# Prompt attention: the causal mask added to the diagonal blocks in PSUM by VectorE, instead of by a product of TensorE

**Trace summary.** One profiled execution on the slowest core, in us unless ns is written; L12 is line 12 of the kernel. 1 busy time (PEld: TensorE's weight loads), 2 busy tenths in 40 slices (PEclk: granted clock), 3 DMA queues, 4 the chain that ended last, 5 costly groups with the idle time before them and its releaser, 6 DMA issues. The chain is left out here.

```text
span 3926.9 us, 77668 instructions
## 1 busy us (share of the span) xinstructions
PE 3688.6 (94%) x30503; PEld 2633.3 (67%) x30503; DVE 2123.7 (54%) x4035; ACT 1288.3 (33%) x2888; POOL 1077.5 (27%) x1173
## 2 busy tenths in 40 slices
PE   7999999999969999989996998888799999999999
PEld 4555666655546666656664887778687786886774
DVE  5443333325656666556666777777554353453452
ACT  3422111004545555446554444444211110120110
POOL 2015535310000000055640101010453452552540
PEclk9999999999989999989997999999899999999999
DMA  3013332332351120031211111110333232322221
GB/s 114 27 44 114 110 92 91 108 119 77 106 123 33 33 66 28 12 81 50 64 49 42 36 40 54 40 38 28 123 117 108 86 103 92 102 93 96 84 81 38
DMA packets 280206, 288.58 MB, mean 73 GB/s; under 512 B 59067, under 2 KB 241561, under 8 KB 276390
## 3 DMA queue, kind: packets, MB, share of 16 engines
q1 hardware_dynamic: 265190, 266.70, 22.5%
q0 software_dynamic: 9904, 15.86, 1.4%
q10 hardware_dynamic: 4752, 1.05, 0.1%
HBM read 218.05 MB, written 65.49 MB: 72 GB/s over the span
## 5 line engine op out<-in xcount | busy, mean ns | idle before, releaser
L1597 PE MATMUL a_S<-a_kh,a_qh 96*128 96x512 f32 (+3 forms) x640 | 292.6, 542 | 13.4 <-DMA a_kh<-kT 13.4
L2001 PE MATMUL s_kn<-s_wuk,s_ckT 128*128 128x512 f32 x528 | 282.9, 617 | 0.0
L1712 DVE TENSOR_REDUCE a_mx<-a_S 128x1 f32<-128x512 f32 (+3 forms) x320 | 192.3, 607 | 123.4 <-PE a_S L1597 77.0
L3302 PE MATMUL m_bk<-hT,m_ws 128*128 128x256 f32 (+1 forms) x1056 | 257.1, 386 | 0.0
L1676 ACT ACTIVATE a_pr<-a_S,a_nm 128x512 f32<-128x512 f32 (+3 forms) x320 | 195.9, 621 | 130.6 <-DVE a_nm L1717 130.2
L3335 PE MATMUL m_bk<-m_wo,m_macc 128*128 128x512 f32 (+1 forms) x544 | 234.3, 592 | 0.0
L374 PE MATMUL z_acc<-hT,z_wg 128*128 128x424 f32 (+1 forms) x640 | 230.6, 520 | 0.7 <-ACT z_xa L763 0.7
L2132 DVE TENSOR_REDUCE s_ssk<-s_sq 128x32 f32<-128x2048 f32 (+1 forms) x72 | 151.6, 2106 | 142.4 <-ACT s_sq L2073 141.5
L1610 PEld LDWEIGHTS a_tb<-ident,a_pr 128*128 128x128 f32 x1088 | 129.1, 142 | 143.0 <-issue 104.7
L3302 PEld LDWEIGHTS m_bk<-hT,m_ws 128*128 128x128 f32 x1056 | 200.6, 190 | 36.2 <-issue 1.4
L1610 PE MATMUL a_tb<-ident,a_pr 128*128 128x128 f32 x1088 | 178.0, 279 | 17.0 <-DVE a_prT L1661 10.0
(11 more groups left out here) (637 smaller groups left out, 8194.9 us busy)
## 6 DMA issues: line engine op xcount, KB each, us to landing
z_wg<-in_w_in SPq DMA_DIRECT2D x27, 1024.0 KB, 6.2
mw<-in_w_in SPq DMA_DIRECT2D x24, 1024.0 KB, 7.6
m_wg<-in_w_in SPq DMA_DIRECT2D x24, 1024.0 KB, 5.3
s_ck<-in_cache_ckv SPq DMA_DIRECT2D x256, 64.0 KB, 1.8
zT<-z_st SPq DMA_DIRECT2D x40, 352.0 KB, 6.1
ra<-zT SPq DMA_DIRECT2D x48, 256.5 KB, 3.3
m_xy<-in_x_prompt SPq DMA_DIRECT2D x16, 512.0 KB, 4.4
out_y_p<-m_xy SPq DMA_DIRECT2D x16, 512.0 KB, 2.9
```

The source lines that it names most:

```text
L1597: last = nc.tensor.matmul(S[:, x, 0:cols], qh[:, h % 3, i * P:(i + 1) * P], kh[:, h % 3, c * W:c * W + cols], start=True, stop=not diag)
L1712: nc.vector.reduce_max(mx[:, m % 2, x:x + 1], S[:, x, 0:cols], AX.X).then_inc(chunk_max, 1)
L2001: nc.tensor.matmul(kn[n % 3][:], ckT[:, r, q], wuk[:], start=True, stop=True).then_inc(kn_done, 1)
L3302: last = mm(dst, lhs[:, q], rhs[:, q], start=(q == 0), stop=(q == HK - 1))
```

**Timings so far.**

- median of 3 runs: 3927.92 us (3927.61 to 3935.4)
- the profiled execution's own time: 3928.59 us
- its span: 3926.9 us
- busy over the span: PE, DVE, ACT: 94%, 54%, 33%
- the attention phase: first and last score product (L1597): 1117.2 and 1650.1 us
- 1250 to 1350 us: PE, DVE, ACT busy: 97.78, 61.68, 54.33 us
- the same stretch: granted TensorE clock: 0.98
- L1600, 128 mask products: busy, mean: 28.3 us, 221 ns
- idle of PE before the transposes (L1610): 17.0 us, 10.0 of it until DVE's copy L1661

**Task.**

```python
def mla_prompt_attn(q, k, v):
    B, T, H, _ = q.shape
    nb = T // Q_BLOCK                       # 16 blocks of 128 queries
    ...
    def one_block(args):
        qi, bi = args
        s = jnp.einsum('bqhd,bkhd->bhqk', qi, k).astype(F32) * SCALE
        qpos = bi * Q_BLOCK + jnp.arange(Q_BLOCK)
        s = jnp.where(kpos[None, :] <= qpos[:, None], s, -jnp.inf)
        pr = jax.nn.softmax(s, axis=-1).astype(v.dtype)
        return jnp.einsum('bhqk,bkhd->bqhd', pr, v)
```

**Patch.** The score product closes its accumulation in every chunk, and the product with the identity is gone. VectorE adds the mask (f32 now, 128x128 in SBUF) in place to the last 128 columns of the diagonal chunk in PSUM, and waits for that addition by a new semaphore before it takes the chunk's maximum. Each of the 64 slots has two diagonal chunks, so 128 products go and 128 additions come. The bf16 identity and its copy in the setup are gone.

```diff
-    identb, causal = masks
+    causal = masks
...
-        gate_ready, gated = p.sem("gtr"), p.sem("gtd")
+        gate_ready, gated, masked = p.sem("gtr"), p.sem("gtd"), p.sem("msk")
...
                     cols = width(i, c)
-                    diag = c == i // 4
                     last = nc.tensor.matmul(S[:, x, 0:cols], qh[:, h % 3, i * P:(i + 1) * P], kh[:, h % 3, c * W:c * W + cols],
-                                            start=True, stop=not diag)
-                    if diag:
-                        last = nc.tensor.matmul(S[:, x, cols - P:cols], identb[:], causal[:], start=False, stop=True)
+                                            start=True, stop=True)
                     last.then_inc(qk_done, 1)
...
                     v.wait_ge(qk_done, NC * m + x + 1)
+                    if c == i // 4:
+                        nc.vector.tensor_tensor(S[:, x, cols - P:cols], S[:, x, cols - P:cols], causal[:], ALU.add).then_inc(masked, 1)
+                        v.wait_ge(masked, 2 * m + r + 1)
                     nc.vector.reduce_max(mx[:, m % 2, x:x + 1], S[:, x, 0:cols], AX.X).then_inc(chunk_max, 1)
...
-        identb = ctx.enter_context(nc.sbuf_tensor("identb", [P, P], BF16))
-        causal = ctx.enter_context(nc.sbuf_tensor("causal", [P, P], BF16))
+        causal = ctx.enter_context(nc.sbuf_tensor("causal", [P, P], F32))
...
-                g.tensor_copy(identb[:], ident[:])
```

More of the change, by code:

```diff
@@ L3558, in build @@
             prep_phase(nc, A, O, hT, ident, zT, qT, kT, v_d, wa_d, pw)
-        prompt_attention_phase(nc, A, ident, (identb, causal), zT, qT, kT, v_d, ocT)
+        prompt_attention_phase(nc, A, ident, causal, zT, qT, kT, v_d, ocT)
         mw = Shared(nc, ctx, "mw", (KD + 4) * 2 * P)
```

**Predicted.** The prediction took TensorE, busy 97.8 us of 100, to bound the attention phase. Even slots gaining 6.7 us and odd slots together nearly nothing made about 6 us less: 3922 us, range 3913 to 3934.

**After the run.** Run time stayed within half a per cent, up by 0.16%.

The kernel after the change takes 3937.9 us (median of 20 runs, 3932.63 to 3945.08), the kernel before, run beside it, 3933.45 us (20 runs, 3926.86 to 3939.89). The ratio is 1.0016, with a 95% interval from 1.001 to 1.0022: slower, clear of noise, and on the other side of the forecast. The two medians differ by 4.5 us; the ratio stands for 6.3 us (3.9 to 8.7). The time lies above the forecast's range, which ended at 3934 us, though the slowdown is one of under 0.2%, to which the forecast gave a chance of 0.42. The median of before in this comparison is itself 5.5 us above the three runs shown earlier, so the forecast is best read as a difference: about -6 us forecast, +4.5 to +6 us measured.

A forecast was written before the change was run, and what follows sets the result against it.

The forecast's parts named there:

- What TensorE gets back: Mask products leaving TensorE in the attention phase: 0.15 us per big row, 0.06 per small, at most 13.4 us in all.
- The length of the addition: VectorE's mask addition of 128 columns: estimated at 0.29 us each, 37 us in all, which its idle 38% can hold.
- the longer chain: From the big row's last scores to its maximum, exponentials and what ScalarE does behind them: grows by about 0.27 us.
- Which odd slots wait: Odd slots: t = 0, 1 lose 0.27 us, t = 2, 3 about 0.1, t from 4 gain 0.15 to 0.2; together nearly nothing.
- even slots keep their 0.21 us: Even slots, where VectorE has the first copy and more value products stand ahead: 32 x 0.21 = 6.7 us gained.
- The way to slower that was named: Additions delay VectorE's copies; transposes wait in most slots, each losing 0.2 to 0.3 us: near 3940 us; slower by over 0.2%: 0.20.

**Why the prediction was wrong.**

The forecast was about 6 us less for the whole kernel; it was slower instead, 3937.9 against 3933.45 us (ratio 1.0016). The main cause: the addition of the mask to the big row stands in the chain from the last scores of a slot through the maximum and the exponentials to the copies that the next transposes wait for, and in at least 25 of the 64 slots this chain, not TensorE, ends last. With the big row's mask alone moved to VectorE the kernel is 0.31% slower than before; with the small row's alone it doesn't differ (ratio 0.9995, 0.9986 to 1.0004); with no mask at all it takes 3923.49 us, 0.24% less, and its attention phase 15.7 us less than after the change. More load on VectorE than the mask brings (48.8 us against 37.3), but behind the maximum, adds 0.32 us to 15 slots where the mask's additions add 2.84.

In the prediction's own terms, over the attention phase of 541.83 us that became 548.71 (one profiled execution of each): the even slots were to give 6.7 us and gave 1.9, and without the chance named below they would have cost 0.6; the odd slots were to add up to nearly nothing and cost 5.4; and the start of the phase, up to the third slot's products with the values, had no term and cost 3.35.

Point by point. Slot m, counted from 0, has t = (m div 2) mod 8, so that t = 7 comes last in each pass of 16 slots and t = 0 first:

- **What TensorE gets back was sized too high.** The prediction took the distance from the mask product's start to the next start as its price: 0.15 us for a big row and 0.06 us for a small one, 0.21 us a slot. A slot that TensorE limits gained 0.12 us (8.35 to 8.23, 7.70 to 7.58). The size for the small row was right (with its mask alone moved, such a slot gained 0.06 us); that for the big row was not: from the last scores to the values' products it is 1.01 us before and 0.96 after, so its mask product had cost 0.05 us. The whole gain is thus at most 64 x 0.12 = 7.7 us, not 13.4, and the forecast of 32 even slots at 0.21 us would have been 3.8 us even if all had kept their gain. The Trainium skill, "TensorE: Matmul & The Clock Gate", section "Step-by-step: what each phase is for", says that loads of weights are pulled ahead of running products. The trace of before agrees: the load of the mask product's weights starts at 1403.25 us, while the scores that started at 1402.82 still run. The distance to the next start was read as the price of the product ahead of it, and for the big row two thirds of it (0.10 of 0.15 us) were there without that product too.
- **The length of the addition was right.** 0.29 us was estimated, 293 ns measured, and the estimate of 0.27 us for the longer chain is what the first odd slot of a pass lost (7.98 to 8.26 us).
- **Which odd slots wait was half right.** The odd slots with t = 0 and 1 were to lose 0.27 us, those with t = 2 and 3 about 0.1, and those from t = 4 on to gain. Those with t = 0, 1, 3 and 4 lost 0.28, 0.19, 0.33 and 0.21 us (3.6 us in the 14 from slot 7 on), those with t = 2 gained 0.07. So t = 3 lost three times its share, and t = 4 and t = 7 lost where a gain was forecast.
- **The step that failed: "even slots keep their 0.21 us".** The prediction held the even slots safe because VectorE has their first copy, and did not ask what VectorE does ahead of that copy. Around a pass boundary VectorE multiplies by a tanh which ScalarE computes behind all exponentials of the big row, and it waits 2.38 us for it. Its product with the tanh, its output and its copy follow in order, so there the whole chain and VectorE's queue lie one behind the other, and the delay of the negated maximum against the values' products grew to 0.94 us, where 0.27 were forecast: VectorE comes 0.50 us late out of the same wait one slot earlier, and has the additions of both rows to do without idle time. The Trainium skill, "TensorE: Matmul & The Clock Gate", section "Architectural detail: the array is 16× 32×32, not 1× 128×128", calls ScalarE and VectorE strictly first in, first out; the trace agrees, as the copy starts at 1248.07 us behind five operations that it doesn't need, though its transposes had been started at 1244.92. The even and odd slots with t = 7 lost 0.87 and 0.62 us instead of gaining 0.12, 4.7 us in the six that stand before a pass boundary. With that product moved one slot later the even ones lose nothing to the change (8.24 us), and the kernel after takes 3924.16 us. The same move in the kernel before gives 3920.06 us: without this wait the mask on VectorE still costs 4.1 us.
- **The start of the phase was not considered.** From the first score product to the values' products of slot 2 it takes 37.17 us, 33.82 before, and slots 3 and 4 lose 0.94 us more. By the rows below about 2.3 of the 3.35 us are an estimate of what TensorE's lower clock costs, and the rest longer waits for the exponentials. Why the clock is lower there stays open: with more load on VectorE behind the maximum TensorE's waits were those of before, and the start still took 2.45 us more, at the lower clock.
- **A part was given back by chance.** The three slots at the pass boundaries took 2.5 us less together than before, since two of them ran at the full clock in the profiled execution of the kernel after, and none in that of before. At equal clock (slot 32, at the lower clock in part in both) such a slot is 0.26 us longer, 12.49 against 12.23.
- **The way to slower that was named came near in size, but not by its own way.** It had the additions delay VectorE's own copies in most slots and end near 3940 us. VectorE's late copy held TensorE in the even slots next to the pass boundaries alone; in the odd slots with t = 0, 1, 3 and 4 it was the chain through ScalarE. So the nearness to 3940 is partly luck.

The sum over the phase: +3.35 for the start, +0.94 for slots 3 and 4, +4.69 for the slots with t = 7, +3.60 for the odd slots with t = 0, 1, 3 and 4, -2.53 for the pass boundaries and -3.18 for the 36 others, together 6.87 of the 6.88 us.

**What to carry to other kernels.**

Before moving a small operation off the busiest engine, ask of each stage what ends last there, and follow the chain through everything that the receiving engine does in order behind it, the rare work at the ends of loops above all. In the 15 slots a 0.29 us addition ahead of a maximum cost more than a longer one behind it, and its product on the busiest engine had been worth 0.06 us. The better find lay in the wait that the trace of before already showed: moving VectorE's product with the tanh one slot later made the kernel before the change 0.33% faster, 3920.06 us, with no change in what is computed.

**What the runs showed of the hardware.**

TensorE's clock fell behind some short stalls and not behind others. At the pass boundary TensorE stands still for 2.0 us in the kernel before; the granted clock then fell for a part of the next transposes and scores, at all three boundaries. Over each of the three slots it is 0.86. A stretch of 12 us around the first in the kernel before (columns: stretch, length, busy time of PE, PEld, DVE, ACT and POOL with counts, granted clock, DMA share, GB/s):

```profile
1260.00:1272.00 12.00, 10.00 (x74) 6.61 (x72) 6.36 (x15) 4.63 (x13) 0.00 (x0) 0.86 0.00 0
```

The same stretch with the product with the tanh moved, where there is no such stall:

```profile
1260.00:1272.00 12.00, 11.90 (x107) 8.29 (x104) 8.73 (x21) 8.16 (x24) 0.00 (x0) 1.00 0.00 0
```

And without any mask, where a stall of 2.07 us was followed by no fall of the clock:

```profile
1259.00:1271.00 12.00, 9.93 (x96) 6.94 (x91) 6.41 (x16) 6.18 (x17) 0.00 (x0) 1.00 0.00 0
```

TensorE's clock has two levels, 1.2 and 2.4 GHz, so a mean of 0.86 is a part of the stretch at the lower and the rest at the higher one: in the kernel before four transposes and a chunk of 512 columns take 1.30 us at the higher (1255.78 to 1257.08) and 2.56 at the lower (1266.00 to 1268.56). The lower level costs 12.49 - 10.83 = 1.66 us for one such slot in the kernel after and 12.18 - 10.49 = 1.69 us without a mask, nearly as much as the stall itself. So the move took 12.23 - 8.35 = 3.88 us out of each boundary where the stall alone was about 2. The stall makes the lower clock possible, not certain: the same slot had it in three of three boundaries before, in one of three after the change and in one of three without a mask. With the big row's mask alone on VectorE it came twice and was longer: a stall of 2.35 us, a granted clock of 0.75 over the slot and 13.9 us for it, and once not at all (10.84 us). These are single executions; what decides it wasn't found.

At the start of the phase the clock differs between kernels. In the 36 us that begin 6 us after the first score product the granted clock is 0.95 in the three kernels with no added work on VectorE, and 0.86 in all five with some, the one whose load stands behind the maximum included. The first is the kernel before, the second the one after, the third the one with the load behind the maximum:

```profile
1123.22:1159.22 36.00, 28.31 (x150) 16.25 (x149) 20.36 (x44) 18.89 (x53) 0.00 (x0) 0.95 0.64 154
```

```profile
1119.64:1155.64 36.00, 26.65 (x125) 15.33 (x123) 18.67 (x44) 17.67 (x49) 0.00 (x0) 0.86 0.62 151
```

```profile
1125.52:1161.52 36.00, 28.75 (x139) 16.76 (x136) 20.25 (x48) 17.88 (x50) 0.00 (x0) 0.86 0.64 153
```

In the kernel after the first low stretch follows a wait of 1.79 us, where the kernel before waited 1.39: four transposes, a chunk of 512 columns and four transposes then take 3.45 us (1122.28 to 1125.73) instead of 1.80 (1125.75 to 1127.55). The next low stretch came in both kernels and was longer in the one after: from the transposes ahead of it to the values' products of slot 2 it is 6.12 us (1144.69 to 1150.81) instead of 5.43 (1145.61 to 1151.04). That gives the estimate of 1.65 + 0.69 = 2.3 us for the clock.

Longer waits don't explain it alone. With the load behind the maximum and with the small row's mask alone on VectorE TensorE waited there no longer than before, to 0.07 us, and the clock was still 0.86. So the added work goes with the lower clock in all eight traces, one of each kernel, but the way from the one to the other is not shown.
